# Gated linear attention: products written in place in two alternating buffers, the first unit moved forward, the zero state left out

**Profile.** The page is one execution under the profiler, slowest core; times in us unless marked ns, Lnnn a source line. Parts: engine busy times, 40 slices in busy tenths (PEclk is TensorE's granted clock), DMA queues, the critical chain, the costliest instruction groups (busy, mean ns, idle before and its releaser), DMA issues. The chain is left out here.

```text
span 2658.5 us, 43227 instructions
## 1 busy us (share of the span) xinstructions
PE 2581.7 (97%) x16812; PEld 2184.8 (82%) x16812; DVE 1959.1 (74%) x3941; ACT 844.6 (32%) x1915; POOL 114.2 (4%) x164
## 2 busy tenths in 40 slices
PE   9999899999999999999999999999999999999998
PEld 8777699979666887568887888888788986798997
DVE  7882599656897478888857776688487568768996
ACT  2133233133553112662233333301454223133431
POOL 0000000010331000000000000010021000000000
PEclk9999999999999999999999999999999999999999
DMA  5353844453211222102223222264221441243443
GB/s 208 126 187 113 298 160 162 175 208 119 104 33 40 82 93 72 56 32 80 80 80 111 80 96 80 96 222 143 96 88 49 151 135 56 96 154 132 168 166 127
DMA packets 87497, 315.75 MB, mean 119 GB/s; under 512 B 9552, under 2 KB 11600, under 8 KB 87296
## 3 DMA queue, kind: packets, MB, share of 16 engines
q1 hardware_dynamic: 78736, 281.18, 29.7%
q0 software_dynamic: 8560, 31.81, 3.4%
HBM read 311.91 MB, written 1.05 MB: 118 GB/s over the span
## 5 line engine op out<-in xcount | busy, mean ns | idle before, releaser
L646 PE MATMUL ps<-sb 128*128 128x128 f32 (+1 forms) x8344 | 1356.3, 325 | 8.3 <-ACT sb L818 3.6
L646 PEld LDWEIGHTS ps<-sb 128*128 128x128 f32 x8344 | 1246.2, 191 | 121.3 <-issue 10.2
L959 PE MATMUL ps<-sb 128*128 128x256 f32 (+1 forms) x2320 | 616.2, 423 | 11.5 <-DVE sb L1038 3.5
L959 PEld LDWEIGHTS ps<-sb 128*128 128x128 f32 x2320 | 438.9, 191 | 170.6 <-issue 94.5
L3721 DVE SCALAR_TENSOR_TENSOR sb<-sb 128x512 f32<-128x512 f32 (+1 forms) x480 | 275.5, 616 | 8.7
L818 ACT COPY sb<-ps 128x256 f32<-128x256 f32 (+1 forms) x221 | 76.1, 345 | 396.6 <-PE ps L646 334.7
L659 DVE TENSOR_TENSOR sb<-sb 128x512 f32<-128x512 f32 x160 | 110.0, 687 | 90.4 <-PE ps L646 57.2
L722 ACT COPY sb<-ps 128x128 f32<-128x128 f32 (+1 forms) x252 | 75.3, 299 | 217.6 <-PE ps L646 213.9
L661 DVE TENSOR_TENSOR sb<-sb 128x512 f32<-128x512 f32 x160 | 110.7, 692 | 5.5
L4375 DVE SCALAR_TENSOR_TENSOR sb<-sb 128x512 f32<-128x512 f32 (+1 forms) x176 | 101.0, 615 | 14.8 <-ACT sb L4321 9.8
L662 DVE TENSOR_TENSOR sb<-sb 128x512 f32<-128x512 f32 x160 | 109.6, 685 | 0.0
(11 more groups left out here) (534 smaller groups left out, 2811.1 us busy)
## 6 DMA issues: line engine op xcount, KB each, us to landing
sb<-in_w SPq DMA_DIRECT2D x530, 512.0 KB, 3.7
sb<-in_wa POOLq DMA_DIRECT2D x44, 512.0 KB, 5.3
sb<-in_crow POOLq DMA_DIRECT2D x5, 512.0 KB, 5.9
sb<-in_two POOLq DMA_DIRECT2D x2, 832.0 KB, 6.6
sb<-in_x SPq DMA_DIRECT2D x2, 512.0 KB, 4.9
sb<-in_ctx POOLq DMA_DIRECT2D x1, 1024.0 KB, 9.0
sb<-in_v_bias POOLq DMA_DIRECT2D x2, 512.0 KB, 3.8
sb<-in_par SPq DMA_DIRECT2D x1, 764.0 KB, 6.7
```

What stands on the lines that cost most here:

```text
L646: ins = pe.matmul(o, w, xs(i), start=(fresh and i == 0), stop=(i == len(ws) - 1), skip_group_check=True)
L959: ins = pe.matmul(o[:, i * n:(i + 1) * n], w, rhs(k), start=(k == 0), stop=(k == kt - 1))
```

**Old kernel.**

| what | value |
|---|---|
| median of 3 runs | 2656.95 us (2656.38 to 2664.14) |
| the profiled execution, its own time | 2660.27 us |
| its span in the trace | 2658.5 us |
| PE busy | 2581.7 us, 97% of the span |
| DVE busy | 1959.1 us, 74% |
| ACT busy | 844.6 us, 32% |
| POOL busy | 114.2 us, 4% |

**Computes.**

```python
def step(state, inp):                       # one chunk of 64 tokens, one direction
    qc, kc, vc, gc = inp
    cum = jnp.cumsum(gc, axis=-2)
    o_inter = jnp.einsum('bhcd,bhde->bhce', qf * jnp.exp(cum), state)
    diff = cum[:, :, :, None, :] - cum[:, :, None, :, :]
    decay = jnp.exp(jnp.where(mask, diff, -jnp.inf))
    att = jnp.einsum('bhid,bhjd,bhijd->bhij', qf, kf, decay)
    o = o_inter + jnp.einsum('bhij,bhje->bhie', att, vf)
    new_state = exp(last) * state + jnp.einsum('bhcd,bhce->bhde', kf * jnp.exp(last - cum), vf)
...
o_c, s_f, s_b = _gla_bidirectional(*_gla_prep(cparts, p), zero, zero)   # context, from a zero state
o, _, _ = _gla_bidirectional(*_gla_prep(parts, p), s_f, s_b)            # own tokens
```

**Change tried.** The two buffers `E` and `QK` become `EQ[0]` and `EQ[1]`. Unit `u` takes `EQ[u % 2]`; differences, exponentials and both products are made in place in it. So POOL and DVE's differences no longer wait for POOL or PE of the unit just before, only for the attention products of the unit before that. The first unit of layer 0 is moved forward into the value projections. For units 0 and 1 of layer 0 `t_gla_O` leaves out the products with the zero state, `v_gla_S` copies instead of adding, and `v_gla_qe` is left out. ACT makes its exponentials ahead of the other work of a unit. In layer 1 the orders of PE, ACT and DVE are rewritten. The number of exponentials, differences and attention products is unchanged.

```diff
-        E = alloc(GH, LEVELS, P)
-        QK = alloc(GH, LEVELS, P)
+        EQ = [alloc(GH, LEVELS, P) for _ in range(2)]
@@ a_gla_in, ScalarE in the value projections @@
-                    if l and j == 3 and i >= 2:
-                        a_own_E(4, range(4) if i == 2 else range(4, LEVELS))
+                    if j == 3 and i >= 2:
+                        levels = range(4) if i == 2 else range(4, LEVELS)
+                        if l:
+                            a_own_E(4, levels)
+                        else:
+                            a_gla_E(0, 0, *list(units(0))[0], levels=levels)
@@ v_gla_in, VectorE in the value projections @@
-            if l == 0:
-                v_gate2(l, 0)
             ve.wait_ge(*step_of("loaded_rowsl%d" % l))
             for j in range(4):
                 pair_sums(g, i + 1 + j)
+                if l == 0 and j in (0, 2):
+                    v_gate2(l, j // 2)
+                if l == 0 and j == 2:
+                    v_gla_diff(0, 0, *list(units(0))[0])
                 if l == 0:
                     v_columns(0, (1, 2, 2, 2)[j])
...
-                if j < 2 and (l or j):
+                if l and j < 2:
                     v_gate2(l, j)
...
+                if l == 0 and j == 3:
+                    v_gla_keys(0, 0, *list(units(0))[0])
+                    v_gla_prod(0, 0, *list(units(0))[0])
@@ t_gla_O @@
-                        ins = pe.matmul(o[:, x * P:(x + 1) * P], S[:, d, hd, et * P:(et + 1) * P], qes[u % 2][:, hd, :],
-                                           start=False, stop=True)
+                        if carried:
+                            ins = pe.matmul(o[:, x * P:(x + 1) * P], S[:, d, hd, et * P:(et + 1) * P], qes[u % 2][:, hd, :],
+                                               start=False, stop=True)
@@ t_gla_1 @@
+            t_r(1, TX, 1)
             t_state(1)
-            t_r(1, TX, 1)
...
+            t_r(1, TX, 3)
             t_state(2)
-            t_r(1, TX, 3)
...
+            t_r(1, TX, 5)
             t_state(4)
             t_state(3)
-            t_r(1, TX, 5)
@@ a_gla_1 @@
             a_r(1, TX, 0)
+            a_own_E(5, range(LEVELS))
             a_turned_keys(1)
             a_turned_keys(4)
-            a_own_E(5, range(EARLY_LEVELS))
             a_own_D(6)
-            a_own_E(5, range(EARLY_LEVELS, LEVELS))
@@ v_gla_1 @@
             v_own_prod(4)
+            v_own_diff(5)
             v_ctx_state(0)
             v_ctx_keys(1)
...
             v_own_queries(4)
-            v_own_diff(5)
+            v_own_att(4)
             v_ctx_state(1)
-            v_own_att(4)
@@ p_gla_prod; p_own_prod alike @@
-                if u > 0 and needs(l, *list(units(l))[u - 1][0:2])[0]:
-                    po.wait_ge(tensor_jobs, at(("job", ("at", l, u - 1, 2))))
                 for lev in range(LEVELS):
                     po.wait_ge(scalar_steps, at(("E", l, u, lev)))
-                    po.tensor_tensor(halves(QK[:, :, lev, :], lev, d), halves(kT[:, :, tok], lev, d), halves(E[:, :, lev, :], lev, d),
-                                     ALU.mult).then_inc(pool_steps, G.step(("Kp", l, u, lev)))
+                    keys = halves(EQ[u % 2][:, :, lev, :], lev, d)
+                    po.tensor_tensor(keys, halves(kT[:, :, tok], lev, d), keys, ALU.mult).then_inc(pool_steps, G.step(("Kp", l, u, lev)))
@@ a_gla @@
-                    a_gla_qe(l, u + 1, *us[u + 1])
+                    a_gla_E(l, u + 1, *us[u + 1])
                 a_gla_first(l, u, *us[u])
                 a_gla_kt(l, u, *us[u])
                 if u < 7:
                     a_gla_ke(l, u + 1, *us[u + 1])
-                    a_gla_E(l, u + 1, *us[u + 1])
+                if 0 < u < 7:
+                    a_gla_qe(l, u + 1, *us[u + 1])
@@ v_gla_S, units 0 and 1 @@
+                    if (ph, i) == ("c", 0):
+                        ve.tensor_copy(S[:, d, 2 * w:2 * w + 2, :], bank(("S", l, u, w)).rearrange("p (a b) -> p a b", b=GDV)).then_inc(
+                            vector_steps, V.step(("free", ("S", l, u, w))))
```

More of the change, by code:

```diff
@@ L2036, in a_gla_in @@
                         gate_steps[i]()
-                    if l and j == 3 and i >= 2:
-                        a_own_E(4, range(4) if i == 2 else range(4, LEVELS))
+                    if j == 3 and i >= 2:
[4 more added lines that the diff above has]
+                            a_gla_E(0, 0, *list(units(0))[0], levels=levels)
                 act.wait_ge(tensor_jobs, at(("job", (key, "b"))))
                 act.copy(vt[:, 0:2, (2 * j + 1) * P:(2 * j + 2) * P], token_pairs(bank((key, "b"))[:, 0:TX])).then_inc(scalar_steps, A.step(("free", (key, "b"))))
-                if l and j == 2:
-                    a_own_D(4)
-                    a_ctx_D(0)
+                if j == 2:
+                    if l:
+                        a_own_D(4)
+                        a_ctx_D(0)
+                    else:
+                        a_gla_ke(0, 0, *list(units(0))[0])
+                        for d in range(2):
+                            a_tile_decay(0, d)
         def v_gla_in(l, n):
@@ L2473, in a_gla_1 @@
             a_r(1, TX, 2)
+            a_own_E(6, range(LEVELS))
             a_turned_keys(2)
             a_turned_keys(5)
-            a_own_E(6, range(EARLY_LEVELS))
             a_own_D(7)
-            a_own_E(6, range(EARLY_LEVELS, LEVELS))
             a_r(1, TX, 3)
@@ L2482, in a_gla_1 @@
             a_r(1, TX, 4)
+            a_own_E(7, range(LEVELS))
             a_turned_keys(3)
-            a_own_E(7, range(LEVELS))
             a_r(1, TX, 5)
@@ L2610, in v_gla_1 @@
             v_own_queries(6)
-            v_own_diff(7, range(5))
+            v_own_diff(7)
+            v_own_att(6)
             v_own_state(4)
-            v_own_diff(7, range(5, LEVELS))
             v_ctx_state(3)
-            v_own_att(6)
             v_own_prod(7)
@@ L2665, in a_gla_ke, with a_gla_E @@
                 a_to_end(l, d, tt, ke, ("Ek", l, u))
-        def a_gla_E(l, u, ph, i, d, tt):
+        def a_gla_E(l, u, ph, i, d, tt, levels=range(LEVELS)):
             if needs(l, ph, i)[0]:
-                for lev in range(LEVELS):
+                for lev in levels:
                     act.wait_ge(vector_steps, at(("diff", l, u, lev)))
                     for half in range(2):
-                        e_ = halves(E[:, :, lev, :], lev, half)
+                        e_ = halves(EQ[u % 2][:, :, lev, :], lev, half)
                         act.activation(e_, e_, ACT.Exp, scale=(-1.0 if half != d else 1.0) / 16).then_inc(scalar_steps, A.step(("E", l, u, lev)))
@@ L2682, in a_gla @@
             us = list(units(l))
-            a_gla_qe(l, 0, *us[0])
-            a_gla_ke(l, 0, *us[0])
-            for d in range(2):
-                a_tile_decay(l, d)
-            a_gla_E(l, 0, *us[0])
             a_fill(l, "start")
```

80 lines of the change are left out of this document (38 added, 42 removed).

**Predicted.** DVE was taken to set the pace of layer 0's units, with PE close behind. Terms of 9.4 - 0.5 = +8.9 us took the span from 2658.5 to 2667.4, forecast as a median of 2665.9 us, range 2652 to 2674.

**After the run.** Change in run time: +0.41%.

The changed kernel took 2668.28 us (median of 8 runs, 2665.57 to 2674.68), the kernel before 2657.80 us beside it (8 runs, 2653.33 to 2669.81). The ratio is 1.0041, with a 95% interval of 1.0028 to 1.0054: slower by 7 to 14 us, with the forecast of 2665.9 a little short. The profiled execution of the changed kernel took 2674.68 us, with a span of 2672.9 us, and is the slowest of its eight. Its mean granted clock is 0.986, that of the others 0.987 to 0.990, so where an argument needs an ordinary execution, I use the experiments that leave the stage in question untouched.

The account below looks back on a forecast made before the run.

Parts of the forecast that it names:

- The stall: Value projections: seven differences ahead of pair 2's first result raise PE's wait from 0.6 to 4.9 us, +4.3.
- I count nothing back: Layer 0's start: later waits for weights, 3.3 us at most, take up none of PE's longer wait.
- The collision moves: Layer 0's units: POOL slows the differences by 2.15 us, where DVE saves 1.85 us on keys and query products.
- Rival D: POOL fits beside the differences for nothing, PE's 17.4 us a unit becomes the bound, 2647.5 us; chance 0.14.
- The period: DVE's time per layer 0 unit becomes 19.38 us, against 18.73 and 19.24 before: no gain.
- The zero state's saving: Unit 0's output in layer 0: PE saves eight products with the zero state, 16 instructions, -1.8 us.
- The slow stretches: PE at granted clock 0.50 behind the value projections' wait and at unit 2's output, +1.7 us each.
- the likeliest case: Rival A, the forecast: stall, no gain in the units, two more slow stretches; 2665.9 us, chance 0.37.
- rival C: Layer 0: PE's wait of about 1.95 us brings a slow stretch in every unit, three more, +5.1, 2671 us; chance 0.15.
- a gain of 0.5 us: Layer 1: moved difference sets, state waits and shorter PE waits come out at -0.5 us, bounds -6 and +4.
- The 4.6 us wait: Layer 1: unit 5's differences ahead of context unit 1's keys raise PE's wait from 1.0 to 4.6 us.
- The sum: Whole kernel: +9.4 us in layer 0 and -0.5 in layer 1 give +8.9 us.

Follow-up runs that it names:

- the two layer 1 runs: Changed kernel with layer 1's PE, ACT and DVE lists as before the change: ratio 1.0008; with only unit 5's differences moved behind context unit 1's keys: 1.0044.

**Why the prediction was right, and where it was not.**

**The stall** was forecast as 0.6 to 4.9 us, with a slow stretch of 1.7 behind it. It was 5.04, the stretch 2.15, and undoing it gave 6 us. "I count nothing back" was too strict: the waits for weights fell from 3.3 to 2.3 us, and a term was missing. The kernel before has a stretch at 0.50 that begins behind these waits, which the prediction does not mention:

```profile
682.97:686.38 3.41, 3.41 (x14) 1.99 (x11) 3.32 (x8) 1.58 (x5) 0.00 (x0) 0.50 0.36 111
```

In the profile after the change it is gone, and in those of the two layer 1 runs too, whose layer 0 is the same; that gives back half of 3.41, 1.7 us. With 4.4 for the stall, 2.15 for its stretch, 1.0 for the weights, 1.7 for this and 1.8 for the zero state, 2.1 us are left where I had 4.2; the second half of unit 0's output was read 2.2 us late (702.50, then 704.68). So unit 2's differences began 1.2 us late and not 3.1, and unit 1's copies were 3.4 us late in place of 5.25. The start of the stage was forecast too dear, the units behind it too cheap.

**The collision moves**, 2.15 us paid for 1.85 saved: shown. All six sets from unit 2 on take 6.43 to 6.45 us; POOL's seven take 7.05 us beside them and 5.08 where it stands beside predicated copies. Rival D, that POOL slips between for nothing, is out; but its other number was good. It said that a unit without collisions takes 17.4 us with PE as the bound, and holding POOL back gave 17.14. The Trainium skill (SBUF — State Buffer, section Who interferes with whom) states that a VectorE instruction with two SBUF inputs and a GpSimd instruction that reads SBUF contend for ports that only one of them can hold, so that the other waits. Six units here agree with it in that both engines are slowed. The exclusion does not cover the whole of each instruction, as far as POOL's times can be read that finely: in the unit shown both run for 4.86 us (726.98 to 731.84), in which DVE gets on by 2.7 us of its undisturbed work (4.30 less the 1.59 before POOL began) and POOL by 2.9 (5.08 less the 2.19 that it worked on behind), 5.6 together. So the price is 2.14 us for seven differences, under the 2.8 us that I had estimated for full exclusion of four products. The predicated copies, with data from PSUM, keep their 5.7 us beside POOL.

**The period** of 19.38 us was for units without a stretch: the run with unit 0's differences later has such a unit, 19.25 us (724.00 to 743.25), and the next in the same execution, with a stretch at 749.49, takes 20.87. The zero state's saving of 1.8 us left out the memset.

**The slow stretches** are where the likeliest case was too mild. I gave one in the units, in front of unit 2's output, and put one in every unit as rival C at 0.15. That one came, behind a wait of 2.05 us. The periods up to it were as forecast: 18.64 us for 18.68, and 20.87 with the stretch for 21.08. The profiled execution has five, behind waits of 1.92 to 4.0 us; two other runs of the same layer 0 show four, and the two with unit 0's differences later three. Three of the five, at the outputs of units 3, 4 and 5, are those of rival C; their periods are 20.88, 20.86 and 21.13 us in place of 19.4. So the lag at unit 6 was 12.0 us in place of 9.4: 4.7 more here, 2.1 less at the start and at unit 2's stretch. I had computed 1.95 us for the wait and known that 1.93 had been followed by a stretch; the chance should have been higher. Since not every such wait brings one (below), C whole and the forecast were both possible, and the median lies between their 2671 and 2665.9. As a term of the median it is not settled (0 to 7 us, above).

**Layer 1** is the term that was mis-sized and had the wrong sign: "a gain of 0.5 us". By the waits it lost 2.2 us, and by the run with the old lists the new orders cost 9 us in the median, of which the waits show 5.5 and the clock 2.5. The step that failed was to balance the moved sets against unit 5's early attention. The terms written down there do not give the gain either: 3.6 for the longer wait, 1.7 for its stretch, 1.3 for the collisions (6.5 less 5.2) and 2 to 4 for the states of units 2 and 3, less 3.8 and at most 3.25 for the two waits, make a loss of 1.5 to 3.6 us, if nothing in them overlaps. The 4.6 us wait came as forecast (4.50), and the 3.77 us wait went. Of the 3.25 us wait nothing was saved: its place was taken by 1.87, 0.59 and 2.55 us of turned keys behind the exponentials and of a PSUM bank that DVE freed late.

**The sum** of +8.9 us met +10.5 by a happy split: 9.4 forecast and about 10 to 12 found in layer 0, -0.5 forecast and 2 or more found in layer 1. These add up to somewhat more than the median moved; in the profiled executions the spans differ by 14.4 us. The number came out well in part by luck: inside layer 0 the cheaper start hid a part of the three stretches.

**What to carry to other kernels.**

When a buffer change lets GpSimd start earlier, ask beside which VectorE instructions it will then stand; here a wait that holds it back until it stands beside predicated copies was worth 24 us, and still 16 for layer 0 alone when the other two faults were mended. These were worth 6 and 9 us while POOL was early, and 6 together once it was held back. Before work is put early into another stage, look for a short wait there that hangs on the engine that is to do it. Here the work cost its full time in front of what PE waited for, and nothing behind that pair's results. And an order in one engine's list is judged with the lists of the others: the same differences moved alone gave nothing, with all three lists put back 9 us.

**What the runs showed of the hardware.**

A wait of PE of about 2 us ahead of a unit's output was followed by 3.41 us at a granted clock of 0.50 (1.2 GHz) in most cases, but not in all. Over the changed kernel and the eight runs made from it that have such waits, there are 24 of 1.92 to 2.31 us in layer 0, and 15 of them brought a stretch. The length did not decide it: in the run with unit 0's differences later a gap of 2.06 us at 727.67 had none, one of 1.92 us at 747.06, in the same code one unit on, had it, and one of 2.28 us at 788.81 had none. The five of 4.0 to 4.1 us all had one, and the four of 1.3 us in the kernel before had none. The price was 1.6 us a unit when DVE waited for that output (20.87 against 19.25 us in one execution).

Over the executions of one kernel the mean granted clock ranged from 0.987 to 0.995, and the time went with it, about 2.2 us for each 0.001 (23 runs of the kernel before in one job, 2648.93 to 2667.66 us, a spread of 19 us). So two single executions of this kernel cannot tell a difference of under 10 us.
